# Queries and keys of two attention branches made as block pairs and loaded back, one rotary step on GpSimd

### Which function is being tuned?

```python
for layer in range(DEPTH_2):
    h = rmsnorm_2(x, norm_g[layer])
    u = jnp.einsum('bsd,dc->bsc', h, w_in[layer])
    (qa, ka, va, fa, za,
     qb, kb, vb, zb,
     qc, kc, vc, zc,
     ga, gb, gc) = jnp.split(u, offsets, axis=-1)

    log_f = jax.nn.log_sigmoid(fa.astype(jnp.float32) + b_forget[layer].astype(jnp.float32))
    ya = forgetting_attention(qa..., ka..., va..., log_f)
    ya = ya.reshape(b, seq, A_W) * jax.nn.silu(za)

    qb_h = apply_rope(qb.reshape(b, seq, B_HEADS, HEAD_DIM), cos, sin)
    kb_h = apply_rope(kb.reshape(b, seq, B_HEADS, HEAD_DIM), cos, sin)
    yb = dilated_mixture_attention(qb_h, kb_h, vb...)
    yb = yb.reshape(b, seq, B_W) * jax.nn.silu(zb)
    ...
    merged = (jax.nn.sigmoid(ga) * jnp.einsum('bsc,cd->bsd', ya, w_br_a[layer])
              + jax.nn.sigmoid(gb) * jnp.einsum('bsc,cd->bsd', yb, w_br_b[layer])
              + jax.nn.sigmoid(gc) * jnp.einsum('bsc,cd->bsd', yc, w_br_c[layer]))
    x = x + jnp.einsum('bsd,de->bse', merged, w_out[layer])
```

### What does the change do?

The queries and keys of the two pairs of A and the three of B are no longer made in the attention. They are five more block pairs at the head of the gate phase, which write their result to a buffer `qk` in device memory (the queries times 0.125; for A also times the row factors). For each head pair the queries and keys are loaded from there once the scores of the pair before are done; for B the same rows are loaded a second time with the halves of each head swapped, and GpSimd does the rotary step of B. In the attention two slots are left to a pair of A or B, the values and the gate input. The bias rows of A's first pair are spread earlier, and for A's second pair the bias is masked after the output of the pair before.

```diff
+QK_PAIRS = 5
+PAIRS = QK_PAIRS + GATE_PAIRS
...
+def pair_slots_of(n):
+    if n < QK_PAIRS:
+        return 2 + 4 * n, 3 + 4 * n
+    return gate_slot_of(PLAIN + 2 * (n - QK_PAIRS)), gate_slot_of(PLAIN + 2 * (n - QK_PAIRS) + 1)
...
 # DMA queue (SyncE)
+            def load_pair(L, n):
+                sp.wait_ge(sem("at_S"), (L * 8 + n) * 16)
+                for q, (dst, name) in enumerate(((qP, "q_in"), (kP, "k_in"))):
+                    sp.dma_start(dst[:, :], qk[2 * n + q]).then_inc(sem(name), 16)
+                    if n == 2 and q == 0:
+                        sp.wait_ge(sem("at_max"), (L * 8 + 1) * 16 + 18)
+                    if n >= 2:
+                        for a in range(4):
+                            b = a ^ 1
+                            sp.dma_start(turned[q][32 * a:32 * a + 32, :], qk[2 * n + q, 32 * b:32 * b + 32, :]
+                                         ).then_inc(sem(name), 16)
...
 # GpSimd
+            def rope_loaded(L, i, q):
+                n = L * 10 + i * 2 + q
+                step, dst, turn = n * 2 + (L + 1) * 2, (qP, kP)[q][:, :], turned[q][:, :]
+                name = ("q_in", "k_in")[q]
+                pool.wait_ge(sem(name), since(name, loaded(L, "B", i) + 80))
+                pool.tensor_tensor(dst, dst, ropeT[:, 0, :], ALU.mult).then_inc(sem("rope_step"), 1)
+                pool.tensor_tensor(turn, turn, ropeT[:, 1, :], ALU.mult).then_inc(sem("rope_step"), 1)
+                pool.wait_ge(sem("rope_step"), step + 2)
+                pool.tensor_tensor(dst, dst, turn, ALU.add).then_inc(sem("a_rope"), 1)
...
-                splits((u + 4) * 2, (u + 18) * 2)
+                for n in range(1, QK_PAIRS):
+                    for j in range(2):
+                        split(j, u + 3 + n, False)
+                    if n == 2:
+                        pool.wait_ge(sem("rope_step"), L * 22 + 2)
+                    if n >= 2:
+                        for q in range(2):
+                            rope_loaded(L, n - 2, q)
+                splits((u + USE_WINDOW) * 2, (u + 13) * 2)
...
 # TensorE
-                for n in range(GATE_PAIRS):
+                for n in range(PAIRS):
                     gate_products(L, n)
...
                     def first_scores():
                         if br == "B":
                             pe.wait_ge(sem("a_rope"), L * 10 + i * 2 + 2)
-                        pe.wait_ge(sem("a_raw"), raw + 2)
+                        else:
+                            pe.wait_ge(sem("q_in"), since("q_in", loaded(L, br, i) + 16))
+                            pe.wait_ge(sem("k_in"), since("k_in", loaded(L, br, i) + 16))
                         scores(0)

                     within = 3
+                    pieces = {4: value_tiles, 5: first_scores, 11: lambda: period(0), 16: lambda: period(1),
+                              21: lambda: period(2)}
...
                         col_gemm(*slots[0], p=0, between=ended)
-                        col_gemm(*slots[1], p=1)
-                        pe.wait_ge(sem("a_raw"), raw + 1)
-                        col_gemm(*slots[2], p=0)
-                        pe.wait_ge(sem("a_raw"), raw + 2)
-                        col_gemm(*slots[3], p=1, between={4: value_tiles, 5: first_scores, 11: lambda: period(0),
-                                                          16: lambda: period(1), 21: lambda: period(2)})
+                        col_gemm(*slots[1], p=1, between=pieces)
...
 # VectorE
-                if br == "A":
-                    if i:
-                        queries(L, i)
-                        output_scale(L, i + (first - 1))
-                        output_low(L, i + (first - 1))
-                        keys(L, i)
-                if br == "B":
-                    for q, raw, dst in ((0, qraw2, qP), (1, kraw2, kP)):
-                        rope(L, L * 10 + i * 2 + q, L * 14 + i * 2 + (2 * first + 1 + q), swaps(L, i * 2 + (q + 1)),
-                             SC[1][:, q, :], SC[1][:, q, :], raw, dst)
-                        if q == 0:
-                            output_scale(L, i + (first - 1))
-                            output_low(L, i + (first - 1))
+                if br == "B" or (br == "A" and i):
+                    output_scale(L, i + (first - 1))
+                    output_low(L, i + (first - 1))
...
-                if br == "A" and i:
+                if br == "A":
                     mask_bias()
                 if br != "C":
                     value_copy(2, L * 6 + i + first)
-                if br == "A" and not i:
-                    mask_bias()
```

More of the change, by code:

```diff
@@ L56 @@
 GATE_PAIRS = (3 * KT - PLAIN) // 2
+QK_PAIRS = 5
+PAIRS = QK_PAIRS + GATE_PAIRS
 SLOT_GATES = 30
-LAYER_USES = 25
-USE_ATT = USE_LAYER + 2
+LAYER_USES = 20
+USE_WINDOW = 8
 UNITS = 7
@@ L416, in build @@
         gates = nc.dram_tensor("gates", [3 * KT, P, T], F32, kind="Internal").ap()
+        qk = nc.dram_tensor("qk", [2 * QK_PAIRS, P, T], F32, kind="Internal").ap()
+        turned = [at("turned_q", YH + 5 * TILE, [P, T]), at("turned_k", YL + 4 * TILE, [P, T])]
         nsum = at("nsum", EX3 + 4 * TILE, [P, T])
@@ L435, in merge_slot @@
         def merge_slot(L, m):
-            return m % 2, first_use(L) + 17 + m // 2
+            return m % 2, first_use(L) + 12 + m // 2
         def norm_weight(L, k):
@@ L481, in swaps @@
         def swaps(L, n, q=0):
-            return L * (7 * SWAP + 3) + n * SWAP + q
+            return L * (SWAP + 3) + n * SWAP + q
         def alternate(rows, odd):
@@ L497, in head_slots, with loaded, scaled, position @@
         def head_slots(L, br, i):
[L499 to L503, removed]
+            u = first_use(L) + 3 + (i if br == "A" else i + 2)
+            return (0, u), (1, u)
+        def loaded(L, br, i):
+            return L * 272 + (16 * i if br == "A" else 80 * i + 32)
+        def scaled(n):
+            return min(n, 1) + 1 if n < QK_PAIRS else n - QK_PAIRS + 3
+        def position(g):
+            return g if g < PLAIN else g + 2 * QK_PAIRS
         block = ctx.enter_context(nc.Block())
@@ L594, in keep, with keep_second, keep_first @@
                 sp.dma_start(gates[n], gated[n % 2][:, :]).then_inc(sem(f"g_kept{n % 2}"), 16)
+            def keep_second(L, n):
+                if n >= QK_PAIRS:
+                    keep(L, PLAIN + 2 * (n - QK_PAIRS) + 1)
+                    return
+                wait(sp, "g_in", L, PLAIN + 2 * n + 2)
+                if n < 2:
+                    wait(sp, "g_scaled", L, scaled(n))
+                else:
+                    wait(sp, "ae_added", L, n + 1)
+                sp.dma_start(qk[2 * n + 1], gated[1][:, :]).then_inc(sem("g_kept1"), 16)
+            def keep_first(L, n):
+                if n >= QK_PAIRS:
+                    keep(L, PLAIN + 2 * (n - QK_PAIRS))
+                    return
+                wait(sp, "g_in", L, PLAIN + 2 * n + 1)
+                sp.dma_start(qk[2 * n], gated[0][:, :]).then_inc(sem("g_kept0"), 16)
+            def load_pair(L, n):
[9 more added lines that the diff above has]
+                                         ).then_inc(sem(name), 16)
             def gate_loads(L):
@@ L599, in part @@
                 def part(n):
-                    return [start + gate_slot_of(PLAIN + 2 * n + q) for q in range(2)]
+                    return [start + slot for slot in pair_slots_of(n)]
                 raw(0, u + 1, start + gate_slot_of(1))
@@ L614, in gate_loads @@
                     keep(L, n)
-                for n in range(GATE_PAIRS):
-                    keep(L, PLAIN - 1 + 2 * n)
-                    if n + 1 < GATE_PAIRS:
+                for n in range(PAIRS):
+                    if n:
+                        keep_second(L, n - 1)
+                    else:
+                        keep(L, PLAIN - 1)
+                    if n == QK_PAIRS + 1:
+                        sp.wait_ge(sem("gate_rows"), L + 5)
+                        wait(sp, "g_kept0", L, 16 * 3)
+                        sp.dma_start(qP[:, :], qk[0]).then_inc(sem("q_in"), 16)
+                    if n + 1 < PAIRS:
                         a, b = part(n + 1)
@@ L626, in gate_loads @@
                     else:
[L627 to L632, removed]
+                        wait(sp, "up_lo", L, PAIRS * UNITS)
+                        raw(1, u + 3, start + 5)
+                    keep_first(L, n)
+                keep_second(L, PAIRS - 1)
+                wait(sp, "g_in", L, PLAIN + 2 * PAIRS)
+                sp.wait_ge(sem("rows_ready"), L * 2 + 2)
+                wait(sp, "g_kept1", L, 16 * 3)
+                sp.dma_start(kP[:, :], qk[1]).then_inc(sem("k_in"), 16)
             def gate_back(L, d):
                 if d == 0:
[L637 to L640, removed]
+                    sp.wait_ge(gemm_done[0], first_use(L) + 12)
+                    sp.wait_ge(gemm_done[1], first_use(L) + 12)
+                    wait(sp, "g_kept0", L, 16 * (2 + PAIRS))
+                    wait(sp, "g_kept1", L, 16 * (2 + PAIRS))
```

(108 more changed lines are left out.)

58 lines of the change are left out of this document (26 added, 32 removed).

### What did one profiled run look like?

How to read it: one execution, slowest core, us unless ns; L and a number is a source line. 1 busy time by engine, 2 the same in 40 slices (tenths; PEclk the granted TensorE clock), 3 DMA queues, 4 the chain that set the end, 5 groups by cost and what they waited for, 6 DMA issues and landing times.

```text
span 3412.5 us, 55095 instructions
## 1 busy us (share of the span) xinstructions
PE 3254.9 (95%) x22070; PEld 2604.8 (76%) x22070; DVE 1971.0 (58%) x2678; ACT 1055.3 (31%) x1725; POOL 1622.7 (48%) x903
## 2 busy tenths in 40 slices
PE   7999789898999999999999999999999999999997
PEld 6878688687888888787877777678878877776786
DVE  7445644648877777883344554566752256444665
ACT  4212344223323333344332232320343233322301
POOL 3333334146777676657822222257478422222475
PEclk9999899999999999999999999999999999999998
DMA  3121100221111111112331211143223311111332
GB/s 137 44 91 44 56 4 4 85 83 53 53 55 41 54 55 55 50 62 99 143 107 44 56 52 47 38 163 121 99 105 106 119 45 50 43 44 50 136 124 87
DMA packets 88252, 247.68 MB, mean 73 GB/s; under 512 B 13072, under 2 KB 24048, under 8 KB 86144
## 3 DMA queue, kind: packets, MB, share of 16 engines
q1 hardware_dynamic: 69664, 189.34, 16.5%
q10 hardware_dynamic: 18400, 55.63, 5.0%
HBM read 191.28 MB, written 42.12 MB: 68 GB/s over the span
## 4 chain that ended last, share of the span: by engine, by line
PE 85%; DVE 8%; ACT 2%; issue 2%; POOL 2%; DMA 0%; DVEq 0%; POOLq 0%; SPq 0%; ACTq 0%
PE ps L943 30%; PE ps L1480 11%; PE ps L1650 9%; PE ps L1510 6%; PE ps L1934 5%; PE ps L1955 4%; PE ps L1740 3%; PE ps L1767 3%; PE ps L1785 3%; DVE sc L3811 2%; PE ps L1255 1%; PE ps L1533 1%; PE ps L1231 1%; PE ps L1618 1%; POOL unit_lo L834 1%
## 5 line engine op out<-in xcount | busy, mean ns | idle before, releaser
L688 POOL TENSOR_TENSOR wH<-wraw,pv 128x1024 fp32r<-128x1024 f32 x135 | 267.0, 1978 | 1221.5 <-PE ps L943 1097.7
L943 PE MATMUL ps<-hH,wH 128*128 128x512 f32 x1488 | 473.9, 400 | 26.3 <-DVE hL L3041 11.7
L943 PE MATMUL ps<-hL,wH 128*128 128x512 f32 x1488 | 466.6, 395 | 0.0
L943 PE MATMUL ps<-hH,wL 128*128 128x512 f32 x1488 | 465.2, 394 | 0.0
L3368 DVE TENSOR_TENSOR xT<-ps,xT 128x512 f32<-128x512 f32 x544 | 366.1, 690 | 60.9 <-PE ps L1510 54.8
L690 POOL TENSOR_TENSOR wL<-wraw,wH 128x1024 fp32r<-128x1024 f32 x135 | 353.7, 2620 | 10.6
L943 PEld LDWEIGHTS ps<-hH,wH 128*128 128x128 f32 x1488 | 274.5, 189 | 88.8 <-issue 17.9
L943 PEld LDWEIGHTS ps<-hL,wH 128*128 128x128 f32 x1488 | 277.8, 189 | 59.0 <-issue 1.7
L943 PEld LDWEIGHTS ps<-hH,wL 128*128 128x128 f32 x1488 | 277.7, 189 | 57.5 <-issue 0.3
L2689 ACT ACTIVATE sc<-sc,stat 128x256 f32<-128x256 f32 (+7 forms) x256 | 171.1, 669 | 163.1 <-DVE stat L3818 102.1
L1767 PE MATMUL ps<-cst,sc 128*128 128x128 f32 x900 | 148.7, 285 | 12.5 <-ACT pt L2709 8.4
(11 more groups left out here) (545 smaller groups left out, 7244.0 us busy)
## 6 DMA issues: line engine op xcount, KB each, us to landing
wraw<-ws SPq DMA_DIRECT2D x158, 512.0 KB, 3.5
gates<-gated SPq DMA_DIRECT2D x48, 512.0 KB, 2.7
sg<-gates SPq DMA_DIRECT2D x16, 1536.0 KB, 6.5
upA<-ws SPq DMA_DIRECT2D x42, 256.0 KB, 3.3
upB<-ws SPq DMA_DIRECT2D x42, 256.0 KB, 2.6
gateA<-ws SPq DMA_DIRECT2D x40, 256.0 KB, 3.5
gateB<-ws SPq DMA_DIRECT2D x40, 256.0 KB, 2.7
xT<-park ACTq DMA_DIRECT2D x2, 4096.0 KB, 12.1
```

Of the source, the lines that this page charges most:

```text
L688: pool.tensor_tensor(wH[:, j, :], wraw[:, j, :], zero, ALU.add).then_inc(w_hi, 1)
L943: mm = pe.matmul(pair(p)[:, half * HALF:(half + 1) * HALF], wp, hp[:, k, half * HALF:(half + 1) * HALF], start=(m == 0 and n == 0), stop=( ...
```

### How long did it take before?

| | us |
|---|---|
| median of three runs (3416.34 to 3417.95) | 3417.03 |
| span of the profiled execution | 3412.5 |
| TensorE busy | 3254.9 (95%) |
| VectorE busy | 1971.0 (58%) |
| GpSimd busy | 1622.7 (48%) |
| ScalarE busy | 1055.3 (31%) |
| TensorE's share of the chain that ended last | 85% |
| `col_gemm` (L943), share of that chain | 30% |
| block pairs of the gate phase (L1650), share of that chain | 9% |
| stretch 2494 to 2692 (gate phase of the last layer), TensorE busy of 198.0 | 192.20 |
| stretch 2840 to 2916 (first pair of B of the last layer), TensorE busy of 76.0 | 73.42 |

### What was predicted before the run?

TensorE was taken to set the time in the last two layers' attention. 3417 - 25 (matmuls saved) + 34 (first dilated pairs) + 14 (other pairs) = 3440, lowered a little to 3436 us; range 3410 to 3456.

### Did it help?

New time over old: 1.0066, so slower.

The changed kernel took 3439.72 us (median of four runs, 3435.84 to 3443.84), the kernel before 3416.71 us beside it: a ratio of 1.0066 (95% interval 1.0052 to 1.0081), slower by 23 us. The profiled execution's span went from 3412.5 to 3433.8 us, by 21.3 us.

What follows compares the result with a forecast made beforehand.

Steps and rivals of the forecast that it cites:

- matmuls saved: Projections against gate-phase block pairs: 21.8 us against 19.3 for two slots, five pairs in two layers, 25 us less.
- wait of the first dilated pair: First pair of B: GpSimd's rotary step waits for late tables; TensorE idles about 17 us per layer, 34 us.
- the other pairs: 2 us each on four later dilated pairs, 3 us each on the second forgetting pairs (bias masking): 14 us lost.
- the 17 that stood in the sum: First dilated pair: about 17 us of TensorE idle in each layer, from six GpSimd passes of 14 to 19.5 us.
- 10 x 2.5: Five pairs in each of two layers move to the gate phase, 2.5 us saved on each: 25 us less.
- the pace of 0.230: Gate phase: 648 matmuls in 148.96 us, 0.230 us each, so 19.3 us for two slots as a block pair.
- The way to a faster kernel that it named: First forgetting pair loses 6 us of waits in both layers, rotary step takes only 12.5 us: 3405 us; faster 0.14.
- the 12.5 us that stood there: GpSimd's rotary step in the case for a faster kernel: only 12.5 us, against 14 to 19.5 in the main forecast.

### Why was the prediction right, and where its terms were off?

It said 3436 us, in 3410 to 3456, with slower at 0.72, from the sum 3417 - 25 (matmuls saved) + 34 (wait of the first dilated pair) + 14 (the other pairs). The kernel took 3439.7 us.

The main cause was the one it named: VectorE scales the rotary tables only after the pair before the first dilated pair, and GpSimd's six passes over queries and keys wait for that, while only some 9 us of matmuls are left to cover them. The changed kernel's trace has TensorE idle for 14.1 us there in each layer, and of what two projections less should have given, the pair lost 32.5 us in the two layers together; 34 us were forecast. With the tables scaled earlier, by GpSimd and not VectorE, the kernel took 3406.6 us, 33 us less, and is 10 us faster than before the change. So the sign of the result hangs on this one start. The engine that does the rotary step mattered less: with the step given back to VectorE and the tables still late the kernel took 3449.3 us, slower still. Its six passes took 9.0 us and not 16.0 and the first dilated pair got 9.3 us back, but the four later ones took 19 us more.

The details of the forecast wait were a little off and nearly cancelled. The tables were ready 7.3 us after the pair's end, not 8.7: scaling the second table took 4.9 us, not 6.5. No split of weights ran on GpSimd beside it, as one did in the kernel before; in the kernel with the rotary step on VectorE a split stood beside it again, and it took 6.5 us again. The idle time was 14.1 us, and not the 17 that stood in the sum; the rest came from TensorE's clock, 2.7 us in the last layer, where the granted clock (1.00 is full speed) is 0.50 over the twelve matmuls behind the wait, and about half of that in the other, where only six matmuls ran slow.

Two terms were mis-sized, by 12.8 and 12.5 us in opposite directions, and that the sum came so near is luck to that extent. The matmuls saved were put at 25 us, "10 x 2.5"; the block pairs gave 37.8: ten pairs took 179.9 us more of gate phase, 18.0 each and not 19.3. In the steady part of the changed kernel's last gate phase 1024 matmuls take 232.0 us, 0.227 us each and 19.0 a pair, so the pace of 0.230 was read too slow: the stretch it was read from begins with matmuls at half clock (granted clock 0.75 over its first 6.7 us, 22 matmuls), and the 629 behind them took 142.3 us, 0.226 us each. The other 10 us came at the head of the phase, where the new pairs have no sigmoids on ScalarE: in the last layer TensorE's wait for ScalarE before the third pair fell from 2.5 to 0.6 us, and the granted clock of the phase rose from 0.98 to 1.00. That part is argued from the two traces and wasn't tried alone.

The other pairs were put at 14 us of loss and lost 26.5 (first pair of A 3.1, second 13.0, later dilated pairs 10.4). Here the step itself was half wrong. It was right that the later dilated pairs hide the rotary step: in the last layer GpSimd's last pass for the second pair ended 2.6 us before the first scores. But what they and the second pair of A waited for was the output of the pair before: reciprocals out to device memory and back, scaled, split, and in A the masks of the bias, all on VectorE ahead of the first maxima. With this output moved into the next pair's softmax alone, the kernel took 3422.5 us, 17 us less, and with the early tables as well 3396.1 us, 21 us below the kernel before. The forecast had looked for the producer that was moved and counted the chain that had merely been hidden behind the same matmuls too low.

The way to a faster kernel that it named, 3405 us, took the 6 us by which the first pair of A was longer than the second for waits that would go. They were work: in the kernel before TensorE is idle for 2.8 us in the first pair of the last layer and 2.4 in the second, and the first has 217 recorded matmuls of projections, the second 193. That pair gave back no waits, and fell 3.1 us short of its two projections over both layers. Nor did the rotary step take the 12.5 us that stood there, but 16.0.

The Trainium skill's "GPSIMD Engine Reference" (section 4.1, Engine selection) recommends VectorE for elementwise work and puts GpSimd at about half its speed with two inputs. The trace agrees on the speed, 2.4 us against 1.22 for a pass over 128x1024; it was no reason to move the step back here with the tables late, since the next scores wait for VectorE's maxima.

### What carries over to other kernels?

Matmuls that are taken out of a stretch take their cover with them: list everything that ran behind them, the chains that the change doesn't touch as well, and compare each with what cover is left. A producer that is moved to an idle engine gains nothing while it waits for an input that a busy engine makes late; look at the start of the moved work, not only at its length. And where one late input decides, moving that input alone can turn the sign: here by 33 us, from 23 us slower to 10 us faster.

### What did the runs show of the hardware?

A wait can cost more than its length. The windows of the changed kernel (length, busy us of PE, PEld, DVE, ACT, POOL, granted clock, DMA):

```profile
2926.60:2932.00 5.40, 5.40 (x16) 3.78 (x14) 0.91 (x6) 0.99 (x4) 3.38 (x2) 0.50 0.00 0
2989.90:2993.80 3.90, 3.90 (x13) 2.77 (x11) 1.23 (x7) 1.44 (x5) 0.00 (x0) 0.56 0.00 0
2016.80:2019.40 2.60, 2.60 (x14) 1.94 (x12) 1.37 (x7) 1.48 (x5) 0.00 (x0) 1.00 0.00 0
```

and one of the kernel with the early tables:

```profile
2962.20:2966.00 3.80, 3.80 (x20) 2.39 (x20) 1.60 (x8) 1.49 (x6) 0.00 (x0) 1.00 0.00 0
```

After 14.1 us of idle TensorE in the last layer the granted clock is 0.50, the level of 1.2 GHz, and twelve matmuls take 5.4 us in place of 2.7; after an equal wait in the other layer only six run at that pace. After the second dilated pair's wait of 2.35 us in the last layer it is 0.56 on the mean, and ten matmuls take 3.9 us in place of 2.3; in the other layer the same pair waits 0.74 us, and the clock stays at 1.00, the 2.4 GHz level. This is part of why the same pair took 58.5 us in one layer and 55.3 in the other. The length of the wait doesn't settle it: in the kernel with the early tables a wait of 2.74 us at the same place of the last layer was followed by a granted clock of 1.00. What does settle it isn't shown here. The Trainium skill's "TensorE: Matmul & The Clock Gate" (Part 1) says that the throttled state is the default and that activity releases it; the drop of the clock behind these waits agrees.

VectorE's passes mostly get longer while GpSimd works: the scaling of a pair's output, 128x1024 with two operands from SBUF, took 1.22 us for the first dilated pair of the last layer in the kernel with the rotary step on VectorE, where GpSimd was idle. In the changed kernel, with GpSimd's passes or splits beside it, it took 2.0 to 3.1 us in seven of the eight pairs that have it; in the eighth it took 1.23, and GpSimd's pass beside it 2.92 in place of 1.89. It stood in the chain of the later pairs: in the second dilated pair it took 1.23 us in one layer and 2.77 in the other, and TensorE then waited 0.74 and 2.35 us for the maxima.
